# Experts' rows fetched by indirect transfers, routing reordered, and one sixth of each expert's weights multiplied in plain fp32

## The diff under test

- Rows: the normed rows go to DRAM (`xn_rows`) and POOL fetches a chunk's 128 rows with one indirect transfer (`gather`); PE turns them (`turn_rows`, 8 transposes). The row numbers and the slots' weights come from four products with two columns (`slot_ids`) and DVE (`row_numbers`). `hotT` is one DVE comparison, no longer four transposes. The weight is applied to y, ahead of the scatter.
- Norms: of tile t as soon as its sum is there, the second-block norm and the final one. Gains come as a row.
- Routing: fewer and wider DVE instructions; logits per token tile.
- First expert: chunk 0 takes expert 0 without waiting for its number, its loads go out ahead of the routing, and chunk 0's splits are spread around it.
- Weights: rows of w1, w3 and w2 are dealt to the partitions so that each reads them contiguously; units 3, 4 and 5 have raw buffers of their own. Unit 5 (the second half of w2) is not split: PE multiplies it as fp32 (`htwhole`, `rawx2`), and ACT and DVE split five units for each chunk, not six.

The diff, cut to its core; removed lines stand in the code above.

```diff
+NORM_AT = (0, 0, 0, 0, 1, 2)
+SCATTER = (4, 6, 7, 2, 3, 5, 0, 1)
...
+        rawx = [at(46 + 8 * n, f"rawx{n}", [P, UNIT]) for n in range(3)]
+        def raw_of(U, j):
+            return raw[:, (U + j) % RING, :] if j < 3 else rawx[j - 3][:, :]
...
+            w1, w3 = (A[n][0].rearrange("e (p k) n -> e p k n", p=P) for n in ("w1_2", "w3_2"))
+            w2 = A["w2_2"][0].rearrange("e (p f) n -> e p f n", p=P)
             u = c.unit
+            def expert_unit(j, e):
+                w, k, nk = ((w1, 0, 4), (w1, 4, 4), (w3, 0, 4), (w3, 4, 4), (w2, 0, 2), (w2, 2, 2))[j]
+                width = UNIT // nk
+                full = raw_full[(u + j) % RING] if j < 3 else s_rawx[j - 3]
+                for k0 in (0, nk // 2):
+                    dst = raw_of(u, j)[:, k0 * width:(k0 + nk // 2) * width].rearrange("p (k n) -> p k n", n=width)
+                    sp.dma_start(dst, w[e, :, k + k0:k + k0 + nk // 2, :]).then_inc(full, 16)
...
+            def next_units(i, after):
+                e = expert_of(after)
+                for j in range(5):
+                    sp.wait_ge(split_done, u + 5 * i + j + 1)
+                    expert_unit(j, e)
+            def whole_unit(i):
+                e = expert_of(i)
+                sp.wait_ge(y_hi, 2 * i)
+                expert_unit(5, e)
+            sp.wait_ge(sum_done, 2 * TOK)
+            for j in range(3, 6):
+                expert_unit(j, 0)
+            for j in range(3):
+                sp.wait_ge(split_done, u + j - 2)
+                expert_unit(j, 0)
             sp.wait_ge(placed, 1)
...
+            for t in range(TOK):
+                pool.wait_ge(xn_done, TOK * (2 * LAYERS + 1) + t + 1)
+                rows(xn_rows[t * P:t * P + P, :], xnl[2][:, t, :], s_xn)
+            pool.wait_ge(ones_done, 1)
+            pool.wait_ge(s_xn, 16 * TOK)
+            def gather(i):
+                pool.wait_ge(gid_done, i + 1)
+                pool.tensor_tensor(ahead[:, 0:1], ones[:, 0:1], ones[:, 0:1], ALU.mult)
+                pool.drain()
+                pool.indirect_dma_start(out=xg[:, :], out_offset=None, in_=xn_rows[:, :],
+                                        in_offset=bass.IndirectOffsetOnAxis(ap=gid[:, 0:1], axis=0)).then_inc(s_xg, 16)
+            gather(0)
...
+            def route(t):
+                take(t)
+                place["route", t] = (t, c.uses[t])
+                for half in range(2):
+                    wait_left(half, t)
+                for k in range(KT):
+                    at_ = slice(t * P, t * P + P)
+                    last = product(bank[t][:, 0:ROUTES], nThi[:, k, at_], nTlo[:, k, at_], wrhi[:, k, :], wrlo[:, k, :],
+                                   k == 0, k == KT - 1)
+                last.then_inc(bank_full[t], 1)
             pe.wait_ge(wr_lo, 1)
...
+            def slot_ids(i, before):
                 pe.wait_ge(hot_done, i + 1)
...
+                pe.wait_ge(weights_set, 1)
+                free(5, before)
+                at_i = slice(i, i + 1) if isinstance(i, int) else bass.ds(i, 1)
                 for t in range(TOK):
...
+                    last = nc.tensor.matmul(bank[5][:, 0:2], hot[:, t, :], idw[:, t, at_i, :].rearrange("p c w -> p (c w)"),
+                                            start=t == 0, stop=t == TOK - 1)
                 last.then_inc(bank_full[5], 1)
...
+            def turn_rows(i, before):
+                pe.wait_ge(s_xg, 16 * (i + 1))
+                for half in range(2):
+                    free(2 + half, before)
+                    for k in range(4):
+                        last = nc.tensor.transpose(bank[2 + half][:, k * P:k * P + P], xg[:, 4 * half + k:D:KT], ident[:, :])
+                    last.then_inc(bank_full[2 + half], 1)
...
             def outof(i):
...
+                free(4, use(i, 1, 2 * i + 1))
+                hi, lo = parts(U, 4)
+                pe.wait_ge(split_done, U + 5 * i + 5)
+                for half in range(2):
+                    b = 6 + half
+                    free(b, use(i, 0, 2 * i))
+                    for f in range(2):
+                        w0 = f * D + half * 512
+                        last = product(bank[b][:, :], hthi[:, f, :], htlo[:, f, :], hi[:, w0:w0 + 512], lo[:, w0:w0 + 512],
+                                       f == 0, False)
+                last.then_inc(first_half, 1)
+                pe.wait_ge(s_rawx[2], 32 * (i + 1))
+                for half in range(2):
+                    for f in range(2):
+                        w0 = f * D + half * 512
+                        last = nc.tensor.matmul(bank[6 + half][:, :], htwhole[:, f, :], rawx[2][:, w0:w0 + 512],
+                                                start=False, stop=f == 1)
+                    last.then_inc(bank_full[6 + half], 1)
...
+            def chunk(i, more_follow=True):
+                into(i, 0)
+                into(i, 1)
+                if more_follow:
+                    slot_ids(i + 1, use(i, 1, 2 * i))
+                into(i, 2)
+                into(i, 3)
+                if not isinstance(i, int):
+                    scatter(i, lambda b: 2 * i + (1 if b == 5 and more_follow else -1 if b in (4, 6, 7) else 0))
+                turn_hidden(i)
+                if more_follow:
+                    turn_rows(i + 1, use(i, 1, 2 * i + 1))
+                outof(i)
+            slot_ids(0, 0)
+            turn_rows(0, 0)
+            chunk(0)
...
+            def chunk(i, more_follow=True):
+                if more_follow:
+                    split_expert(i + 1, 0, (first_half, F + 3 * i + 1))
+                    split_expert(i + 1, 1, (bank_full[0], u[0] + use(i, 1, 2 * i)))
+                full(0, use(i, 1, 2 * i))
                 nc.scalar.activation(msg[:, :], bank[0][:, :], ACT.Silu).then_inc(bank_free[0], 1)
...
+                if more_follow:
+                    split_expert(i + 1, 2, (first_half, F + 3 * i + 2))
+                    split_expert(i + 1, 3, (bank_full[1], u[1] + use(i, 1, 2 * i)))
+                full(4, use(i, 1, 2 * i + 1))
+                nc.scalar.activation(htwhole[:, :, :].rearrange("p k n -> p (k n)"), bank[4][:, 2 * P:4 * P], ACT.Copy)
+                nc.scalar.activation(hthi[:, :, :].rearrange("p k n -> p (k n)"), bank[4][:, 0:2 * P], ACT.Copy)\
                     .then_inc(ht_hi, 1)
...
+            def first_best(src, best, hot):
                 link(v.tensor_reduce(each(best, 1), src, AX.X, ALU.max))
                 link(v.tensor_tensor(each(hot), src, over(each(best, 1)), ALU.is_ge))
...
+            def row_numbers(n):
+                full(5, n)
+                v.tensor_copy(sinfo[:, 1, :], bank[5][:, 0:2]).then_inc(bank_free[5], 1)
+                done(5, n)
+                v.tensor_scalar(gid[:, :], sinfo[:, 1, 0:1], -1.0, 0.0, ALU.add, ALU.max).then_inc(gid_done, 1)
+            row_numbers(1)
...
+                done(5, use(i, 1, 2 * i))
+                if not isinstance(i, int):
+                    done(7, 2 * i - 1)
+                v.tensor_copy(sinfo[:, 0, :], sinfo[:, 1, :]).then_inc(slot_info, 1)
+                if more_follow:
+                    one_hots(i + 1)
+                    split_expert(i + 1, 0)
+                    dve.wait_ge(slot_info, i + 1)
+                    row_numbers(use(i, 2, 2 * i + 1))
+                    split_expert(i + 1, 1)
+                    split_expert(i + 1, 2)
+                done(0, use(i, 1, 2 * i))
+                full(1, use(i, 1, 2 * i))
                 v.tensor_tensor(mh[:, :], bank[1][:, :], msg[:, :], ALU.mult).then_inc(bank_free[1], 1)
                 if not isinstance(i, int):
...
+                    done(1, 2 * i)
+                    for b in (4, 6, 7):
+                        add_rows(i, b, 2 * i)
+                    for b in (2, 3):
+                        add_rows(i, b, 2 * i + 1)
                 dve.wait_ge(ht_hi, i + 1)
...
+                v.tensor_tensor(htlo[:, :, :].rearrange("p k n -> p (k n)"), bank[4][:, 0:2 * P],
                                 hthi[:, :, :].rearrange("p k n -> p (k n)").bitcast(F32), ALU.subtract)\
                     .then_inc(bank_free[4], 1)
...
+                if not isinstance(i, int):
+                    add_rows(i, 5, 2 * i + 2 if more_follow else 2 * i + 1)
+                    for b in (0, 1):
+                        add_rows(i, b, 2 * i + 1)
+                if more_follow:
+                    rows_lo(i + 1, 0)
+                    rows_lo(i + 1, 1)
+                    split_expert(i + 1, 3)
+                dve.wait_ge(slot_info, i + 1)
+                v.tensor_scalar(hotT[:, :], tokrow[:, :], sinfo[:, 0, 0:1], None, ALU.is_equal).then_inc(hott_done, 1)
+                if more_follow:
+                    split_expert(i + 1, 4)
                 for b in (6, 7):
                     dve.wait_ge(y_hi, 2 * i + b - 5)
                     cs = slice((b - 6) * 512, (b - 6) * 512 + 512)
...
```

(74 more changed lines are left out.)

634 lines of the change are left out of this document (250 added, 384 removed).

## The program it belongs to

```python
def hier_moe(xn, w_group, b_group, w_sub, b_sub, w1, w3, w2):
    ...
    gl = (t @ w_group).astype(jnp.float32) + b_group.astype(jnp.float32)
    gp = jax.nn.softmax(gl, axis=-1)
    g_w, g_sel = lax.top_k(gp, 1)
    sl = jnp.einsum('td,gde->tge', t, w_sub).astype(jnp.float32) + b_sub.astype(jnp.float32)
    sl = jnp.take_along_axis(sl, g_sel[:, :, None], axis=1)[:, 0]
    sp = jax.nn.softmax(sl, axis=-1)
    top_p, top_e = lax.top_k(sp, MOE_TOPK)
    top_p = top_p / jnp.sum(top_p, axis=-1, keepdims=True)
    expert_id = g_sel * EXPERTS_PER_GROUP + top_e
    combine = jnp.einsum('tk,tke->te', g_w * top_p, jax.nn.one_hot(expert_id, N_EXPERTS, dtype=jnp.float32))
    out = jnp.zeros((b * s, d), jnp.float32)
    for e in range(N_EXPERTS):
        hid = jax.nn.silu(t @ w1[e]) * (t @ w3[e])
        out = out + combine[:, e:e + 1] * (hid @ w2[e]).astype(jnp.float32)
    return out.astype(xn.dtype).reshape(b, s, d)

    h = h + merged @ w_out[l]
    h = h + hier_moe(rmsnorm_2(h, g_ffn[l]), w_group[l], b_group[l], w_sub[l], b_sub[l], w1[l], w3[l], w2[l])
    return rmsnorm_2(h, g_final)
```

## Baseline

| | before |
|---|---|
| time, median of 3 (lowest to highest) | 2905.41 us (2901.99 to 2909.22) |
| time of the profiled execution / its span | 2897.47 us / 2895.7 us |
| granted TensorE clock, mean | 0.979 |
| busy: PE, DVE, ACT, POOL | 2759.8, 1605.3, 1122.4, 53.1 us |
| moved by DMA | 308.99 MB, mean 107 GB/s |
| last addition after `w_out` | starts at 2331.45 us, 0.70 us long |
| first load of a routed expert's unit | issued 2375.52 us, landed 2384.30 us |
| last chunk's low half of y / its first scatter | 2871.91 us / 2873.41 us |

### One profiled run, no edit

One profiled execution on the slowest core, in us unless ns is written; L12 is line 12 of the kernel. 1 busy time (PEld: TensorE's weight loads), 2 busy tenths in 40 slices (PEclk: granted clock), 3 DMA queues, 4 the chain that ended last, 5 costly groups with the idle time before them and its releaser, 6 DMA issues.

```text
span 2895.7 us, 35279 instructions
## 1 busy us (share of the span) xinstructions
PE 2759.8 (95%) x13205; PEld 2264.0 (78%) x13205; DVE 1605.3 (55%) x2601; ACT 1122.4 (39%) x1854; POOL 53.1 (2%) x99
## 2 busy tenths in 40 slices
PE   6999999999999999999999999999999958999997
PEld 5777878888787788888887877888777847787885
DVE  4435653444555466544445365674544447878787
ACT  4454332222244534422223334333333225555554
POOL 1000000000000000000000001000000100000000
PEclk9999999999999999999999999999999979999998
DMA  5212333322222123432322221211122216666563
GB/s 167 87 59 66 106 98 97 101 92 96 87 88 73 52 84 131 134 100 89 101 97 67 73 87 56 77 59 58 62 96 77 58 58 230 220 203 232 192 227 132
DMA packets 166503, 308.99 MB, mean 107 GB/s; under 512 B 11906, under 2 KB 59138, under 8 KB 165888
## 3 DMA queue, kind: packets, MB, share of 16 engines
q1 hardware_dynamic: 161344, 292.87, 30.5%
q0 software_dynamic: 5056, 14.73, 1.8%
HBM read 302.25 MB, written 4.22 MB: 106 GB/s over the span
## 4 chain that ended last, share of the span: by engine, by line
PE 88%; DVE 6%; ACT 4%; issue 2%; DMA 1%; DVEq 0%; SPq 0%; POOL 0%; ACTq 0%; POOLq 0%
PE bank L730 24%; PE bank L732 23%; PE bank L731 23%; PE bank L1243 4%; PE bank L1079 2%; DVE wlo L1852 2%; PE bank L1106 1%; ACT whi L1330 1%; PE bank L1278 1%; PE bank L903 1%; PE bank L927 1%; PE bank L1093 1%; PE bank L752 1%; PE bank L1279 1%; DMA raw<-in_w 0%
## 5 line engine op out<-in xcount | busy, mean ns | idle before, releaser
L1852 DVE TENSOR_TENSOR wlo<-raw,whi 128x2048 fp32r<-128x2048 f32 (+2 forms) x177 | 399.4, 2259 | 552.5 <-ACT whi L1330 552.0
L730 PE MATMUL bank<-whi,nThi 128*128 128x512 f32 (+1 forms) x1408 | 581.4, 413 | 3.7 <-DVE wlo L1852 2.2
L1330 ACT ACTIVATE whi<-raw 128x2048 fp32r<-128x2048 f32 (+2 forms) x177 | 333.5, 1886 | 601.2 <-PE bank L732 595.7
L732 PE MATMUL bank<-whi,nTlo 128*128 128x512 f32 (+1 forms) x1408 | 553.4, 393 | 0.0
L731 PE MATMUL bank<-wlo,nThi 128*128 128x512 f32 (+1 forms) x1408 | 551.9, 392 | 0.0
L730 PE MATMUL bank<-nThi,whi 128*128 128x512 f32 x864 | 341.9, 396 | 0.7 <-DVE nTlo L1882 0.7
L732 PE MATMUL bank<-nThi,wlo 128*128 128x512 f32 x864 | 338.3, 392 | 0.0
L731 PE MATMUL bank<-nTlo,whi 128*128 128x512 f32 x864 | 338.2, 391 | 0.0
L730 PEld LDWEIGHTS bank<-whi,nThi 128*128 128x128 f32 x1408 | 276.6, 196 | 74.3 <-issue 25.1
L732 PEld LDWEIGHTS bank<-whi,nTlo 128*128 128x128 f32 x1408 | 276.2, 196 | 55.5
L731 PEld LDWEIGHTS bank<-wlo,nThi 128*128 128x128 f32 x1408 | 277.4, 197 | 45.3
(11 more groups left out here) (406 smaller groups left out, 4008.4 us busy)
## 6 DMA issues: line engine op xcount, KB each, us to landing
raw<-in_w SPq DMA_DIRECT2D x202, 512.0 KB, 4.2
raw<-in_w_in SPq DMA_DIRECT2D x144, 512.0 KB, 4.6
raw<-in_w_ffn_in SPq DMA_DIRECT2D x88, 512.0 KB, 4.5
raw<-in_w_ffn_out SPq DMA_DIRECT2D x44, 512.0 KB, 4.0
raw<-in_w_out SPq DMA_DIRECT2D x24, 512.0 KB, 4.7
raw<-in_w_gate SPq DMA_DIRECT2D x24, 512.0 KB, 4.2
raw<-in_w_branch SPq DMA_DIRECT2D x12, 512.0 KB, 4.6
raw<-in_w_mem_kv SPq DMA_DIRECT2D x8, 512.0 KB, 4.8
```

The costliest lines, as they stand in the source:

```text
L730: nc.tensor.matmul(o, lh, rh, start=first, stop=False)
L732: return nc.tensor.matmul(o, ll, rh, start=False, stop=last)
L1330: return nc.scalar.activation(whi[:, s, 0:width], raw[:, s, 0:width], ACT.Copy)
L1852: return v.tensor_tensor(wlo[:, s, 0:width], raw[:, s, 0:width], whi[:, s, 0:width].bitcast(F32), ALU.subtract)
```

## Expected

PE was taken to bound the kernel, busy 99.75 of 100 us. Chunks 64 us, the stretch ahead 35, norms and tail 8, and two or three for the last chunk: 2905 - 109 = 2796 us, range 2765 to 2838.

## Timing with the edit

The kernel now needs 2.7% less time.

The kernel after takes 2828.74 us (median of four, 2814.53 to 2829.74) against 2903.7 us (four, 2899.28 to 2909.22): 75 us less, a ratio of 0.9731 with a 95% interval of 0.971 to 0.9751. The forecast was 2796 us.

A forecast was written before the change was run, and what follows sets the result against it.

The forecast's parts named there:

- fifteen chunks going from 29.3 to 25 us: Fifteen later chunks of the loop: each falls from 29.3 to 25 us, 15 x 4.3 = 64 us won.
- the stretch ahead of them: From the last addition after w_out to chunk 1: chunk 1 begins near 2390, not near 2426, 35 us won.
- norms by tile and the end: Norms done tile by tile and the turned tail of the kernel: together about 8 us won.
- the last chunk: End of the loop: the last chunk has no successor to gather for, perhaps two or three us more won.
- the gather taken off PE: In each chunk the one-hot gather leaves PE, 76.1/10.25 = 7.4 us less PE work.
- PE's work: PE's work in a chunk after gather, transposes, tiny products and fp32 are counted: about 23.9 us.
- the low part of the hidden tile: In each chunk htlo waits behind five additions on DVE, so 25 us a chunk was expected over PE's 23.9 us.
- The unit left in plain fp32: Unit 5 in each chunk: fp32 costs PE about 0.9 us more, DVE loses one split of 2.29 us.
- weights already split, a routing chain about 10 us shorter and no gather: Ahead of chunk 1: the reasons given for its beginning near 2390, 35 us won; the gather there was 8.99 us.
- The new way of the rows: Rows by indirect transfer: eight transposes (1 us) and four tiny products (0.6 us) a chunk; no cost named ahead of chunk 1.
- The strongest rival of the forecast: In the loop each chunk waits 8 us for the late indirect transfer, 33 us a chunk, 2916 us; slower had chance 0.03.

## Afterwards

### Why the prediction had the direction right and the gain nearly half too large

The forecast was 2796 us, 109 us less than before: 64 us from fifteen chunks going from 29.3 to 25 us, 35 us from the stretch ahead of them, 8 us from norms by tile and the end, and two or three more from the last chunk. Measured were 75 us less in the times and 68.9 us in the traces: the forecast gain is 45% above the measured one.

**The main cause of the gain is the gather taken off PE.** Before, PE was busy 99.75 of 100 us in the chunks, and a chunk took 29.6 us; after, 24.9 us. With products of the gather's size put back on PE, 64 records a chunk, and nothing else changed, a chunk took 30.6 us and the kernel 2910.87 us (one execution): all the gain was gone. That step was right. PE's work was forecast at 23.9 us a chunk and is 23.4 us by its busy time (93.4% of 25.1 us). The chunks gave 71.4 us for the 64 forecast: the chunk before was in truth 29.6 us, not 29.3, which is some 4 us of the difference, and the last chunk, which gathers for no successor, took 21.9 us where the others took 25.1, 3 us that the forecast had counted apart. That a chunk came out at the 25 us forecast is partly luck: the rest above PE's work was put down to the low part of the hidden tile, waiting behind five additions on DVE, and what PE did wait for is the indirect transfer, 1.6 us a chunk, with two chunks at 26.9 us for the clock.

**The unit left in plain fp32 gives nothing that the times can tell.** With unit 5 split again the kernel took 2831.07 us (2827.55 to 2834.43), against 2828.74 us. PE then has 0.9 us less to do for a chunk, as the forecast priced it, and DVE and ACT one piece of 2.3 and 1.9 us more. DVE is busy 90% of the time, PE waits 2.1 us for each transfer and not 1.6 us, and the first fourteen chunks take 25.9 us for 25.1, the last 18.5 for 21.9. This was tried with the contiguous dealing of the weights alone.

**The step that failed is the stretch ahead of the chunks.** The forecast had chunk 1 begin 35 us earlier, from "weights already split, a routing chain about 10 us shorter and no gather". From the first addition after w_out to the end of chunk 0 the traces have 125.3 us before and 121.9 us after: 3.4 us.

| piece | before | after | difference |
|---|---|---|---|
| first addition to the last logits | 47.4 | 52.3 | +4.9 |
| to the first one-hots (the DVE chain that sorts) | 23.0 | 13.0 | -10.0 |
| to the low half of chunk 0's rows | 14.7 | 23.1 | +8.4 |
| to the end of chunk 0's low half of y | 40.2 | 33.5 | -6.7 |

- The new way of the rows was counted as nothing, and that is the term that failed most: 8.4 us more where the forecast had a gain. Before, these 14.7 us held chunk 0's gather and, next to it on the queues, the wait for the first weights. (The first unit was there at 2379.3 us; the 2384.30 us of the table before are the second unit's landing.) After, 23.1 us go to row numbers by PE and DVE, POOL, the transfer, transposes and splits. POOL stands 8.64 us ahead of its first indirect transfer; with one such transfer issued early it stood 1.21 us, this piece took 17.8 us, and chunk 0 ended 6.4 us sooner.
- The DVE chain got shorter by just the 10 us forecast, but the logits came later. Put back to their old form they came after 48.0 us. Part of that is the clock: in two traces that keep the new form (one with unit 5 split, one with the weights dealt as before) half clock began 3 us later, and they came after 49.6 us.
- The trace after has 68 us at half clock in the whole stretch, the trace before 44 us. Chunk 0's matmuls started at half clock, and from its rows' low half to its end it took 33.5 us, where a later chunk takes 24.9 us. So the last piece gave 6.7 us, though a gather of 8.99 us is gone from it and its weights lay ready.

**The end** gave 6.1 us for about 8 forecast with the norms. **Not forecast** was that the stages ahead of the change took 12.0 us more in the trace, with 81.9 us at half clock there and 58.0 before. The instructions of PE, DVE and ACT are the same. The six traces of edited kernels have 71.7 to 81.9 us at half clock and come to the first addition 6.2 to 12.2 us later than the one trace before, which was itself 6 us faster than the median before. One execution of the kernel after took 2814.53 us where three took 2829 us. Whether the change has a part in it stays open.

**The strongest rival of the forecast was there in part.** It had each chunk wait for the indirect transfer behind the 1 MB units, 8 us for each. The wait exists, but is 1.6 us for a chunk, with the transfer landing 9.2 us after its issue. What it costs is more than itself. With the weights dealt to the partitions as before, 2.4 KB packets and not 3.6 KB, the transfer landed after 7.4 us, PE no longer waited for it, and the kernel took 2806.0 us (2799.72 to 2810.44), 23 us less. So the contiguous dealing, a part of the change that the forecast passed over, took back nearly a quarter of what it could have won. "DMA: Bandwidth & Descriptors" of the Trainium skill says in its section "Queues, rings and completion order" that each DMA engine takes turns between queues packet by packet. The two landing times would fit that rule if a turn takes longer with larger pieces of the weights. The runs do not show the turns themselves, the packets of 3.6 and 2.4 KB that the profile counts need not be those of the rule, and the dealing changes the order of the addresses together with the size of the pieces. The transposes that were adapted with it are not the cause: those of a chunk's rows take 1.16 us with either dealing.

**The clock is the second price of a gap.** Before, no matmul in the loop had half clock. After, with a wait of 0.8 to 2.0 us in each chunk, two chunks had it behind the longest waits (2.01 us), seen in steps of 0.43 us between matmuls for 0.23 us. They took 26.9 us where the other twelve of the first fourteen took 24.4 to 25.1. With the early transfer alone eight chunks had it, behind waits of 1.8 to 2.3 us; the loop took 12 us more, and the 6.4 us won in the head did not show in the time (2828.94 us, one execution). Why eight and not two stays open. With the dealing as before added, PE's wait for the transfer was gone and with it the half clock, at 24.2 us a chunk. Of the 12.0 us that the loop loses to the contiguous dealing (373.1 against 361.1 us) the two long chunks are some 4 us beyond the others, the longer wait in all of them the rest. "TensorE: Matmul & The Clock Gate" of the Trainium skill tells in "HAM oscillation — how this bites in real kernels" of a kernel that falls to the half clock again and again as PE waits for its next load; the traces show the same return here, in two to eight of the chunks.

### What to carry to other kernels

When an engine that is busy all the time loses work to a transfer, the gain is that work less the new wait; price the whole way of the transfer (indices, issue, landing behind the other queues, turning), once for the first use, where nothing hides it, and once for the loop. Ask of every load beside it what it does to the small transfer that a matmul waits for: larger packets can be the wrong choice. And read the granted clock in the stretch that changes, since a gap of 2 us on PE can cost nearly as much again behind it: from the transposes to the end of the chunk 11.1 us and not 9.5 us.

### What the runs showed of the hardware

- POOL's first indirect transfer starts 8.64 us after its drain (14.41 us after a memset, where it was issued in another stage), later ones about 1 us. "GPSIMD Engine Reference" of the Trainium skill, section "2.1 Instruction dispatch", gives about 6 us for the first call of a freshly loaded kernel; that this gap is such a load is not shown.
- Half clock in a chunk is short and shows twice in the trace: the granted clock is 0.50 from 2502.7 to 2506.1 us, and the steps between matmuls are 0.43 us from 2504.3 to 2506.0 us.
- With 2.4 KB packets the loop's transfers ran at 0.78 DMA share and 283 GB/s, with 3.6 KB packets at 0.77 and 268 GB/s, and the 512 KB pieces of the weights landed after 4.7 and 5.2 us in the median, not 4.9 and 6.0 us: the smaller packets were not slower.
- An indirect transfer of 128 rows of 4 KB landed in 5.2 us at best (the last one, for the last chunk) and 9.1 us in the median of the kernel after, and kept POOL 2.19 us.
- An fp32 product of 512 columns takes 43.1/48 = 0.90 us in the loop, where three fp32r ones at full clock take 0.69 us.
